# The last dense tile's sums: copied out of PSUM by ScalarE and added by GpSimd

## The edit

After each round ScalarE copies tile 4's sums from PSUM into one of two SBUF buffers (`part`), and GpSimd adds the copy to the tile's running rows. VectorE adds tiles 0 to 3 alone (`NV` = 4). GpSimd's add of round q stands in its program between the gathers of slots 3 and 4 of round q + 2. ScalarE's copy stands before its two copies of the next `v` block. The gather ring's semaphores of the first stage are used again in this one, with their counts continued.

```diff
+NV = ND - 1
...
+        part_sb = sb("part_sb", BIG + 18 * D, 2 * D)
+        part = [part_sb[:, k * D:(k + 1) * D] for k in range(2)]
...
-        row_in = [sem(f"row_in{k}") for k in range(RING)]
-        row_used = [sem(f"row_used{k}") for k in range(RING)]
+        row_in, row_used = row_in_p, row_used_p
...
@@ GpSimd
+            def add_part(q):
+                pool.wait_ge(part_out, q + 2)
+                y = xn[:, NG + NV, :]
+                if q:
+                    pool.wait_ge(part_add, q)
+                else:
+                    pool.wait_ge(y_add, ND)
+                pool.tensor_tensor(y, y, part[q % 2], ALU.add).then_inc(part_add, 1)
+
+            add_at = {slots_of(q + 2)[0] + 4: q for q in range(NP - 2)}
             for n in range(2 * NG_S * NSLOT):
                 g, v, c = n // (2 * NSLOT), n // NSLOT % 2, n % NSLOT
+                if n in add_at:
+                    add_part(add_at[n])
                 pool.wait_ge(row_used[n % RING], use(n))
...
+            for q in range(NP - 2, NP):
+                add_part(q)
@@ ScalarE
+            def take_part(q):
+                act_e.wait_ge(y_mm, q * ND + 3 * ND)
+                if q >= 2:
+                    act_e.wait_ge(part_add, q - 1)
+                evac(part[q % 2], wide[NV % 2][:, :]).then_inc(part_out, 1)
...
+                if q:
+                    take_part(q - 1)
                 for e in range(2):
                     hi_part(1, q, e)
...
+            take_part(NP - 1)
@@ TensorE
                 for t in range(ND):
-                    pe.wait_ge(y_add, q * ND + t + (ND - 1))
+                    if t == 0:
+                        pe.wait_ge(part_out, q + 1)
+                    else:
+                        pe.wait_ge(y_add, q * NV + t + (ND - 1))
@@ VectorE
-                        if q:
+                        if q and t < NV:
                             add(q, t)
...
-            for t in range(ND):
+            for t in range(NV):
                 add(NP, t)
...
+            dve.wait_ge(part_add, NP)
+            ln_stats(NG + NV)
```

More of the change, by code:

```diff
@@ L78 @@
 ROWS = [(2, 3)] * (NT - NG - 1) + [(1, 4)]
-assert 2 * HN == TD and 2 * NSLOT % RING == 0 and 2 * NSLOT % RING_P == 0
+assert RING == RING_P and 2 * HN == TD and 2 * NSLOT % RING == 0 and 2 * NSLOT % RING_P == 0
 WIDE_A, NARROW_B = 4, 4
@@ L341, in build @@
         started = sem("started")
+        part_out, part_add = sem("part_out"), sem("part_add")
         x_cur = sem("x_cur")
@@ L357, in use @@
         def use(n):
-            return n // RING + 1
+            return 2 * NG_P * NSLOT // RING + n // RING + 1
         def slots_of(q):
@@ L494, in _ @@
                 load_v(2 * (NP - 1) + e, e)
-            sp.wait_ge(y_add, ND * NP + ND)
+            sp.wait_ge(y_add, NV * NP + ND)
             sp.wait_ge(gated, 2 * NP + 2)
@@ L856, in _ @@
             act_e.sem_inc(hid_done, 2)
+            act_e.sem_inc(part_out, 1)
             for i in range(ND):
@@ L1713, in add @@
                 dve.wait_ge(y_mm, n + (2 * ND + 1))
-                dve.wait_ge(y_add, n + 1)
+                dve.wait_ge(y_add, (q - 2) * NV + t + (ND + 1))
                 nc.vector.tensor_tensor(xn[:, NG + t, :], xn[:, NG + t, :], wide[t % 2][:, :], ALU.add)\
@@ L1725, in _ @@
                 ln_stats(t)
-            for t in range(ND):
+            for t in range(NV):
                 add(NP, t)
-                dve.wait_ge(y_add, ND * NP + t + 1)
+                dve.wait_ge(y_add, NV * (NP - 1) + ND + t + 1)
                 ln_stats(NG + t)
+            dve.wait_ge(part_add, NP)
+            ln_stats(NG + NV)
             ln_apply(4, 0, NT, y_done, 2, 32)
```

## The computation

```python
def chunk(xc):                       # 128 tokens
    ...                              # scores, top 16 of each head -> eidx
    g = jax.nn.softmax(best, axis=-1)
    act = jax.nn.gelu(jnp.einsum('td,thkd->thk', xc, u[eidx]))
    coef = g * act
    return jnp.einsum('thk,thkd->td', coef, v[eidx])
...
x = layer_norm(DEEPNORM_ALPHA * x + peer(x, ...), ln2_g, ln2_b)
```

## Baseline

| what | value |
|---|---|
| time, median of 3 runs | 3609.11 us (3605.34 to 3618.81) |
| span of the profiled execution | 3616.2 us |
| the profiled execution's own device time | not given apart from the three runs |
| busy, TensorE matmul | 3030.9 us (84%) |
| busy, VectorE | 3211.3 us (89%) |
| busy, ScalarE | 960.2 us (27%) |
| busy, GpSimd | 1801.3 us (50%) |
| data moved | 950.03 MB, mean 263 GB/s |

### One profiled run, no edit

How to read it: one execution, slowest core, us unless ns; L and a number is a source line. 1 busy time by engine, 2 the same in 40 slices (tenths; PEclk the granted TensorE clock), 3 DMA queues, 4 the chain that set the end, 5 groups by cost and what they waited for, 6 DMA issues and landing times.

```text
span 3616.2 us, 46747 instructions
## 1 busy us (share of the span) xinstructions
PE 3030.9 (84%) x15310; PEld 2405.5 (67%) x15310; DVE 3211.3 (89%) x5783; ACT 960.2 (27%) x1599; POOL 1801.3 (50%) x1627
## 2 busy tenths in 40 slices
PE   8899993778991013878699999999999999999995
PEld 5454441554581012666599888899999988889884
DVE  4368889997999998787699999999999999999998
ACT  1310011662010003778222222222222222222220
POOL 0015777434477603888455544455455555555550
PEclk9799997999996556999899999999999999999997
DMA  8116999547899400656998899989988989998983
GB/s 270 39 57 241 405 399 372 160 126 265 289 400 369 170 0 1 140 124 148 314 324 317 317 327 322 322 309 323 322 317 312 322 307 330 337 327 316 318 319 130
DMA packets 448540, 950.03 MB, mean 263 GB/s; under 512 B 193552, under 2 KB 220304, under 8 KB 448400
## 3 DMA queue, kind: packets, MB, share of 16 engines
q0 software_dynamic: 184320, 671.17, 50.9%
q1 hardware_dynamic: 264080, 277.32, 24.3%
HBM read 899.09 MB, written 49.28 MB: 262 GB/s over the span
## 4 chain that ended last, share of the span: by engine, by line
PE 25%; DVE 18%; issue 8%; DMA 2%; ACT 1%; DVEq 0%; SPq 0%; POOL 0%; POOLq 0%; ACTq 0%
PE twin L1218 12%; PE twin L1235 12%; DVE xln L1715 4%; DVE wbuf L1636 3%; DVE xln L1647 3%; DVE peer_sb L1647 2%; DVE gate_sb L1670 1%; DVE al_sb L1674 1%; ACT uh_sb L632 1%; DVE ul_sb L1445 1%; DMA spread_gates<-wbuf 1%; DMA spread_gates<-big 1%; DVE vl_sb L1445 1%; DVE peer_sb L1636 0%; DVE gb L1636 0%
## 5 line engine op out<-in xcount | busy, mean ns | idle before, releaser
L619 POOL DMA_INDIRECT wbuf<-in_pu,idx_sb x288 | 354.7, 1231 | 333.9 <-DVE gate_sb L1636 248.3
L619 POOL DMA_INDIRECT wbuf<-in_pv,idx_sb x288 | 345.7, 1200 | 331.6 <-DVE xln L1647 144.2
L1218 PE MATMUL twin<-xh_sb,uh_sb 128*128 128x320 f32 x2048 | 467.7, 310 | 26.0 <-DVE ul_sb L1445 26.0
L1218 PE MATMUL twin<-xl_sb,uh_sb 128*128 128x320 f32 x2048 | 467.7, 310 | 0.0
L1218 PE MATMUL twin<-xh_sb,ul_sb 128*128 128x320 f32 x2048 | 467.3, 309 | 0.0
L1235 PE MATMUL twin<-vh_sb,ah_sb 128*128 128x512 f32 x1280 | 407.0, 399 | 28.0 <-DVE xln L1715 22.3
L1715 DVE TENSOR_TENSOR xln<-xln,twin 128x1024 f32<-128x1024 f32 x320 | 389.0, 1216 | 28.1 <-PE twin L1235 26.4
L1235 PE MATMUL twin<-vl_sb,ah_sb 128*128 128x512 f32 x1280 | 398.0, 392 | 0.0
L1235 PE MATMUL twin<-vh_sb,al_sb 128*128 128x512 f32 x1280 | 396.5, 391 | 0.0
L1218 PEld LDWEIGHTS twin<-xh_sb,uh_sb 128*128 128x128 f32 x2048 | 345.4, 188 | 31.4 <-issue 23.6
L602 POOL TENSOR_SCALAR big<-small,big 128x128 f32<-128x128 f32 x288 | 257.5, 905 | 212.0 <-ACT big L632 182.4
(11 more groups left out here) (230 smaller groups left out, 6175.2 us busy)
## 6 DMA issues: line engine op xcount, KB each, us to landing
wbuf<-in_ut SPq DMA_DIRECT2D x128, 512.0 KB, 7.3
wbuf<-in_pv SPq DMA_DIRECT2D x128, 512.0 KB, 5.8
spread_gates<-wbuf SPq DMA_DIRECT2D x5, 4096.0 KB, 21.2
spread_gates<-big SPq DMA_DIRECT2D x5, 4096.0 KB, 20.8
gate_sb<-spread_gates SPq DMA_DIRECT2D x64, 320.0 KB, 5.7
big<-spread_gates SPq DMA_DIRECT2D x64, 320.0 KB, 6.3
wbuf<-in_dft_sample SPq DMA_DIRECT2D x4, 2048.0 KB, 18.9
xln<-in_x SPq DMA_DIRECT2D x10, 512.0 KB, 7.4
```

Source lines behind the costliest of these rows:

```text
L619: pool.indirect_dma_start(ring[n % RING], None, (pu, pv)[v], bass.IndirectOffsetOnAxis(ap=idx[:, NG_P + g, c:c + 1], axis=0))\
L1218: last = nc.tensor.matmul(act_psum[e][:, h, 0:HN], lhs[:, e, k, :], rhs[:, k, h * HN:(h + 1) * HN], start=(k == 0 and rhs is xh and lhs is ...
```

## Timing with the edit

Slower: a run takes 4.9% more time than it did.

The change made the kernel slower: 3791.36 us (median of 4 runs, 3786.62 to 3794.11) against 3608.35 us for the kernel before (median of 4 runs), a ratio of 1.0493 with a 95% interval of 1.0476 to 1.0511. The profiled execution took 3794.11 us by its own time, over a span of 3792.3 us.

The account below looks back on a forecast made before the run. The prediction took VectorE's wait for slot 4's late row to bound each round: 10.35 us until it lands plus about 19.4 us of work, 29.75 us, 1.45 us more. Over 62 rounds that adds 90 us: 3700 us, 3610 to 3790.

Parts of the forecast that it names:

- That little could be won: TensorE's matmuls waited only 15.3 us for VectorE's adds in 1500 us, so the 64 rounds gain at most about 18 us.
- The time at which the row of slot 4 is used: In VectorE's round: row wanted after six operations at 6.9 us, got at 10.35 us, gather leaving at 4.85, landing taking 5.5.
- the 4.85 us that were added up: Slot 4's gather leaves 4.85 us into VectorE's round: sums' end 0.6, copy 1.05, two hand-overs of 0.2, add 2.8.
- the hand-overs: Two steps of 0.2 us each, counted with ScalarE's copy between tile 4's sums and GpSimd's add.
- the sum: Forecast round: slot 4's row at 10.35 us, then about 19.4 us of remaining work; 29.75 us, 1.45 us more.
- the rest of the round: VectorE's work after slot 4's row arrives: about 19.4 us, from 27.5 busy less the add and the first six operations.
- The way to the other side: Gathers land within 4 us, VectorE's freed time covers the wait, TensorE sets the round: 3595 us; chance within 0.5% 0.19.

## Afterwards

### Why the prediction was right about the cause and half the size

The prediction was slower, 3700 us (3610 to 3790), because the gathers behind GpSimd's add would leave too late. The kernel took 3791.36 us: 183 us more than before where some 90 were forecast, and 1.4 us above the upper bound.

**The main cause** is the place of the add in GpSimd's queue. It stands between gathers of the next rows, waits there for ScalarE's copy (8.7 us a round of GpSimd's time), then takes 2.66 us, and the rows behind it come too late. A second cause lies on top: while GpSimd's add reads SBUF, a VectorE operation with two operands in SBUF can stand still. Four kernels separate the two, by the mean time of a round (28.28 us in the kernel before):

- Neither: with the add moved eight gathers further back and replaced by writes of zeros, 28.07 us (3598.96 us in all).
- The stop alone: with the add moved eight gathers further back, 29.85 us (3710.09 us). VectorE waited for no row.
- The held queue alone: with the writes of zeros in the add's own place, 31.13 us (3787.98 us). No VectorE operation was longer.
- Both, the change itself: 31.15 us (3791.36 us).

The two do not add up, because a stop ahead of a late row shortens the wait for it. The writes held the queue 1.0 us longer than the add (3.79 against 2.77 us from their start to the next gather). A short add, of 32 of the 1024 columns, held it there 0.74 us and gave 29.11 us. An estimate by a straight line between these two puts the held queue alone, at the add's own length, at 29.11 + 2.02 x (2.77 - 0.74) / (3.79 - 0.74) = 30.45 us. So by this estimate some 2.4 of the 3.08 us between neither and both are the queue's, and some 0.7 us more are the stop's.

**That little could be won: right.** The prediction held that at most about 18 us could come from VectorE's freed time, since TensorE waited only 15.3 us for adds in 1500 us. With GpSimd's add cut to 32 columns and out of the gathers' way the kernel took 3597.48 us, 19 us less than the kernel before timed beside it (ratio 0.9945, 0.9928 to 0.9962). The median round was 27.72 us, and TensorE's matmuls were busy 98 to 99% of the two stretches of 300 us: it was TensorE that set the round.

**The time at which the row of slot 4 is used: nearly right, for a reason that was half right.** Slot 4 is the fifth gathered row of a round, the first one behind GpSimd's add. Its use was forecast at 10.35 us after VectorE begins the round, with a wait of 3.45 us for it; the mean was 9.49 us. The gather left earlier than the 4.85 us that were added up, 3.65 us in the median: tile 4's sums ended 0.28 us before VectorE's round began and not 0.6 us into it, the hand-overs, for which no row gave the 0.2 us each, took 0.04 us (sums to copy) and 0.08 us (copy to add), and the add 2.63 us for 2.8. Its landing took 6.0 us in the median rather than 5.5. But of the 2.56 us by which slot 4 was used later than the 6.93 us before, only 0.40 us was a wait for that row. 1.51 us was one VectorE operation standing still (the first that forms the low part of the `v` block), and 0.48 us was that operation's wait for the block's high part, which ScalarE now copies after the sums. Neither was in the sum. With writes of zeros in place of the add nothing stood still, and VectorE did wait 2.79 us a round for the row of slot 4.

**The step that failed: the rest of the round.** The prediction let the work behind slot 4 follow without a gap, 19.4 us. It took 31.15 - 9.49 = 21.66 us. Only one late row had been counted, but the rows behind it are late too: after the hold GpSimd's gathers leave 2.07, 2.26 and 1.25 us apart in the median (an issue of 0.94 to 1.98 us each and a gap of 0.30), while VectorE uses a row every 1.14 us. What makes some issues twice as long as others was not tried. Slot 5, whose gather also took 0.5 us longer to land than slot 4's, was waited for 1.23 us a round, three times as long as slot 4, and slots 6 and 7 a further 0.14 us. The wait for the high part of the `u` block adds 0.61 us, of which 0.30 us was there before. These are 1.98 of the 2.26 us that are missing. The 2.26 us, less the 0.86 us by which slot 4 was earlier than forecast, are the whole of the 1.4 us a round that the sum was short.

**The stop of VectorE was left out altogether.** Moved to where no gather waits, GpSimd's add of 2.43 us turned a row operation (the multiplication of a gathered row, with both operands in SBUF) of 1.22 us into one of 3.68 us. Beside GpSimd's writes of zeros the same operations kept their 1.22 us, and beside a whole GpSimd add of 2.39 us two adds from PSUM took their usual 1.22 us each. So what is stopped is an operation with both operands in SBUF, by a GpSimd operation that reads SBUF. The Trainium skill states this on its page "SBUF — State Buffer", in "Who interferes with whom": such a pair contends for the shared read interface, a GpSimd operation that only writes does not, and a VectorE operation with at most one SBUF input, outside VectorE's 2-port performance modes, does not. The trace agrees in all three, with the figures just given. It also shows that the stop goes both ways: in 48 rounds of the change a row operation had begun 0.6 to 0.9 us ahead of GpSimd's add; it kept its 1.22 or 1.28 us, and the add took 2.63 us in the median, against 2.42 us in the 8 others. The VectorE operation behind it was the one that stood still.

**The way to the other side, that gathers land within 4 us of an empty queue, did not come about in the change**: the gather of slot 4 landed 6.0 us after it began to leave, in the median, though none had left for 13.1 us before it. It was not far off, though. With the add cut to 32 columns at the same place, the gather of slot 4 landed in 4.3 us after 12.1 us without a gather and was not waited for; yet the kernel took 3649.70 us, since the rows of slots 5 and 6 were still late. What makes 6.0 us of 4.3 us was not tried.

**What repairs it.** The add cut into three pieces of 0.92 us, each released by the row just ahead of one of VectorE's adds from PSUM, some 20 us after its copy is there, took 3601.09 us (ratio 0.9959, 0.9945 to 0.9973): faster than before by 0.4%, and 190 us less than the change.

### What to carry to other kernels

An operation put into a queue that also issues transfers is priced by what stands behind it: note when its operand is ready, compare it with when the next transfer would have left, and count every late row, at the pace at which that queue catches up. An add handed from VectorE to GpSimd relieved VectorE here only where it ran beside VectorE operations that read one operand from SBUF; beside row operations with two it took twice what it freed (2.2 us a round for 1.14 us). Before moving work off an engine, look at which engine waits: here TensorE waited 15 us for VectorE in 1500 us, and the best kernel won 0.5%.

### What the runs showed of the hardware that was not expected

- GpSimd's add of 128x1024 float32 stops a VectorE operation with two SBUF operands for as long as it runs (1.22 to 3.68 us); an operation that had begun 0.3 us or more ahead of it kept its time, in the change and in the three other runs where the whole add met such operations. Writes of zeros of 0.95 us each stop none, and the adds from PSUM run beside it at their usual 1.22 us.
- Beside adds from PSUM alone GpSimd's add takes 2.39 to 2.41 us in every round. In the changed kernel, where it mostly begins while a row operation with two SBUF operands is under way, it takes 2.66 us in the mean, and 3.19 us, at most 4.35 us, in the change with ScalarE's copy moved behind the `v` block.
- The first 512 KB gather after 12 to 13 us without gathers landed in 6.0 us in the median of the change and in 4.3 us in the run with an add of 32 columns; the gather of the same slot took 6.8 us in the kernel before.
- The issue of such a gather took GpSimd from 0.94 to 1.98 us, so that after a hold the gathers leave up to 2.28 us apart.
